# Softmax-branch q and k products at 512 columns, with the add split between ScalarE and VectorE

**Profiler page.** The page is one execution under the profiler, slowest core; times in us unless marked ns, Lnnn a source line. Parts: engine busy times, 40 slices in busy tenths (PEclk is TensorE's granted clock), DMA queues, the critical chain, the costliest instruction groups (busy, mean ns, idle before and its releaser), DMA issues. The chain is left out here.

```text
span 1609.6 us, 21447 instructions
## 1 busy us (share of the span) xinstructions
PE 1564.4 (97%) x8412; PEld 880.9 (55%) x8412; DVE 632.2 (39%) x1181; ACT 496.7 (31%) x791; POOL 291.4 (18%) x179
## 2 busy tenths in 40 slices
PE   9999999999999999999999999999999999999998
PEld 8843333333333333233333233598899888888886
DVE  7842222121212212122121121386576456668752
ACT  6431111111111111111111111366556553467753
POOL 3500000000000000000000000274333324435552
PEclk9999999999999999999999999999999999999999
DMA  9699999999999999999999999644234224556542
GB/s 349 234 376 372 427 427 428 428 426 427 428 426 429 426 428 426 428 428 428 428 429 428 427 428 427 250 158 157 84 115 143 80 105 170 198 169 210 182 184 105
DMA packets 94889, 507.67 MB, mean 315 GB/s; under 512 B 10059, under 2 KB 35448, under 8 KB 70104
## 3 DMA queue, kind: packets, MB, share of 16 engines
q1 hardware_dynamic: 94568, 505.97, 77.9%
q10 hardware_dynamic: 240, 0.55, 0.1%
HBM read 505.46 MB, written 1.05 MB: 315 GB/s over the span
## 5 line engine op out<-in xcount | busy, mean ns | idle before, releaser
L190 POOL TENSOR_TENSOR low<-ring,high 128x1024 fp32r<-128x1024 f32 x81 | 201.2, 2484 | 1259.3 <-ACT high L187 1259.1
L1735 PE MATMUL ps<-ring,x 128*64 128x512 f32 x1536 | 341.9, 595 | 19.5 <-DMA ring<-in_w_up 19.5
L1735 PEld LDWEIGHTS ps<-ring,x 128*64 128x64 f32 x1536 | 106.0, 137 | 251.2 <-issue 208.6
L187 ACT CAST high<-ring 128x1024 fp32r<-128x1024 f32 x162 | 167.6, 1051 | 107.7 <-PE ps L1984 28.9
L1777 PE MATMUL ps<-ring,x 128*64 128x512 f32 x752 | 170.3, 595 | 0.8 <-DVE x L1595 0.8
L190 DVE TENSOR_TENSOR low<-ring,high 128x1024 fp32r<-128x1024 f32 x81 | 106.6, 1316 | 97.9 <-ACT high L187 97.2
L1580 DVE TENSOR_SCALAR hT<-ps 128x512 f32<-128x512 f32 x32 | 22.1, 692 | 295.3 <-PE ps L1735 295.3
L1735 PE MATMUL ps<-extra,x 128*64 128x512 f32 x512 | 114.7, 595 | 5.6 <-DMA extra<-in_w_up 5.6
L1949 PE MATMUL ps<-hTb,high 128*128 128x512 f32 x464 | 116.3, 393 | 0.5 <-PEq L2906 0.5
L1777 PEld LDWEIGHTS ps<-ring,x 128*64 128x64 f32 x752 | 51.8, 137 | 99.1 <-issue 97.8
L1647 ACT COPY gpickT<-ps 128x256 f32<-128x256 f32 x32 | 11.9, 372 | 282.4 <-PE ps L1759 282.4
(11 more groups left out here) (519 smaller groups left out, 2302.1 us busy)
## 6 DMA issues: line engine op xcount, KB each, us to landing
ring<-in_w_down SPq DMA_DIRECT2D x52, 2048.0 KB, 32.6
ring<-in_w_gate SPq DMA_DIRECT2D x48, 2048.0 KB, 31.1
ring<-in_w_up SPq DMA_DIRECT2D x47, 2048.0 KB, 30.9
ring<-in_w_in SPq DMA_DIRECT2D x22, 2048.0 KB, 8.4
extra<-in_w_gate SPq DMA_DIRECT2D x16, 2048.0 KB, 31.5
extra<-in_w_up SPq DMA_DIRECT2D x16, 2048.0 KB, 29.6
extra<-in_w_down SPq DMA_DIRECT2D x14, 2048.0 KB, 34.4
ring<-in_w_up SPq DMA_DIRECT2D x24, 1024.0 KB, 6.5
```

What stands on the lines that cost most here:

```text
L187: eng.copy(hi, self.raw(u)).then_inc(self.sem("high_split"), 1)
L190: eng.tensor_tensor(lo, self.raw(u), hi.bitcast(F32), ALU.subtract).then_inc(self.sem(who + "_split"), 1)
L1735: last = pe.matmul(bank[h * CAP:(h + 1) * CAP, :], xg[:, c, kh, :], w[:, c, h * 512:(h + 1) * 512], start=False, stop=kh == 1 and c == 3)
```

**Timings so far.**

- median of 3 runs: 1613.18 us (1613.13 to 1615.85)
- the profiled execution: 1611.28 us, span 1609.6 us, granted clock 0.998
- PE busy: 1564.4 us (97%)
- VectorE, ScalarE, GpSimd busy: 632.2, 496.7, 291.4 us
- HBM traffic over the span: 315 GB/s; about 428 GB/s in most slices of the expert loop

**Computes.**

```python
proj = jnp.einsum('bsd,de->bse', hn, w_in[l])
(fq, fk, fv, ff, gq, gk, gv, ga, gb, gz, gate_fox, gate_gdn) = split_in(proj)
log_f = jax.nn.log_sigmoid(ff.astype(jnp.float32) + fox_f_bias[l].astype(jnp.float32))
y_fox = fox_attention(fq.reshape(B, S, FOX_HEADS, FOX_HEAD_DIM),
                      fk.reshape(B, S, FOX_HEADS, FOX_HEAD_DIM),
                      fv.reshape(B, S, FOX_HEADS, FOX_HEAD_DIM), log_f)
qkv = jax.nn.silu(causal_dwconv(jnp.concatenate([gq, gk, gv], axis=-1), gdn_conv_w[l]))
...
y = (jax.nn.sigmoid(gate_fox) * jnp.einsum('bse,ed->bsd', y_fox, w_branch_fox[l])
     + jax.nn.sigmoid(gate_gdn) * jnp.einsum('bse,ed->bsd', y_gdn, w_branch_gdn[l]))
```

**Change tried.** The softmax branch's q and k (`fq`, `fk`) use `columns_wide`: eight units in eight banks for each head group instead of four. ScalarE copies the half S:2S of a bank, VectorE then adds the half 0:S and releases the bank; VectorE's casts of those units are made beside the adds. ScalarE casts one unit earlier in the first group's first product (`ahead(5)`). In the first mixer ScalarE takes two of the four evacuations of the normed activations, and two of VectorE's casts move. The first expert leaves out the scatter of the zeroed result and gathers the next expert's rows later; the last expert scatters behind both of its first products.

```diff
@@ first mixer, ScalarE
+            splits.ahead(act, "high", 4)
+            for j in (2, 3):
+                bank = banks.take(act, ("n1", j))
+                for c in (2 * j, 2 * j + 1):
+                    last = act.activation(hT[:, c, :], bank[:, (c % 2) * S:(c % 2 + 1) * S], ACT.Copy, scale=prm1[:, c:c + 1])
+                banks.release(last, ("n1", j))
@@ first mixer, VectorE
-            k.evacuate(v, banks, "n1", prm1[:, 0:8])
+            k.evacuate(v, banks, "n1", prm1[:, 0:8], (0, 1))
@@ experts, TensorE
-                    if final and m == 0:
-                        scatter_before(i)
-                if rnd is None and r == 0:
-                    pe.wait_ge(sem("zeroed"), 2)
-                if not final:
+                if not (rnd is None and r == 0):
                     scatter_before(i)
...
-                if not final:
+                first = rnd is None and r == 0
+                if not final and not first:
                     gather(nxt)
...
+                if final:
+                    keep_busy(pe, bank, ones, 1)
                 bank_moved(pe, AT, i)
...
                     if kh == 0:
                         last.then_inc(sem("first_half_used2"), 1)
-                        if not final:
+                        if first:
+                            gather(nxt)
+                        elif not final:
                             turned(nxt)
                 bank_full(last, DOWN)
+                if first:
+                    turned(nxt)
@@ banks.plan
-                   ("fq", hg, 0), ("fq", hg, 1), *[("ss", hg, j) for j in range(4)], *[("rb", hg, h) for h in range(HG)],
-                   ("fk", hg, 0), ("fk", hg, 1), *[("kq", hg, h) for h in range(HG)],
+                   *[("fq", hg, q) for q in range(4)], *[("ss", hg, j) for j in range(4)], *[("rb", hg, h) for h in range(HG)],
+                   *[("fk", hg, q) for q in range(4)], *[("kq", hg, h) for h in range(HG)],
@@ second mixer, ScalarE
                             if j == 0:
                                 ahead(4)
                                 gate_columns()
+                            else:
+                                ahead(5)
...
-                for j in range(2):
-                    bank = banks.take(act, ("fq", hg, j))
-                    last = act.activation(fqk[:, 0, 2 * j:2 * j + 2, :], bank.rearrange("p (h s) -> p h s", h=2),
-                                          ACT.Copy, scale=float(P) ** -0.5)
-                    banks.release(last, ("fq", hg, j))
+                for q in range(4):
+                    bank = banks.take(act, ("fq", hg, q))
+                    act.activation(fqk[:, 0, q, :], bank[:, S:2 * S], ACT.Copy, scale=float(P) ** -0.5)\
+                        .then_inc(sem("fox_taken"), 1)
@@ second mixer, VectorE
-                units.ahead(v, "low0", UNITS_GROUP * hg + 16)
+                def fox_added(w, a, scale):
+
+                    for q in range(4):
+                        units.ahead(v, "low0", UNITS_GROUP * hg + 12 + 4 * a + q + 1)
+                        bank = banks.take(v, (w, hg, q))
+                        v.wait_ge(sem("fox_taken"), 8 * hg + 4 * a + q + 1)
+                        part = fqk[:, a, q, :]
+                        banks.release(v.scalar_tensor_tensor(part, bank[:, 0:S], scale, part, ALU.mult, ALU.add), (w, hg, q))
+
+                fox_added("fq", 0, float(P) ** -0.5)
                 for h in range(HG):
                     bank = banks.take(v, ("rb", hg, h))
...
+                fox_added("fk", 1, 1.0)
                 for h in range(HG):
                     banks.moved(v, ("rb", hg, h))
@@ second mixer, TensorE
-                both_f(u0 + 12, "fq", hg)
+                columns_wide(pe, units, banks, u0 + 12, [("fq", hg, q) for q in range(4)], hTb)
...
-                both_f(u0 + 16, "fk", hg)
+                columns_wide(pe, units, banks, u0 + 16, [("fk", hg, q) for q in range(4)], hTb)
```

More of the change, by code:

```diff
@@ L1030, in _ @@
             banks.release(last, "gates")
+            splits.ahead(v, "low0", 8)
             banks.moved(v, "gates")
@@ L1037, in _ @@
             v.tensor_tensor(m_parts[:, 1, :], rows[:, M, :], m_parts[:, 0, :].bitcast(F32), ALU.subtract).then_inc(sem("negm"), 1)
-            splits.ahead(v, "low0", 8)
             conv(2)
@@ L1066, in _ @@
                 v.tensor_scalar(inv[:, n, :], tcount[:, :], 1.0 / (2 << n), None, ALU.max).then_inc(sem("inv"), 1)
-            splits.ahead(v, "low0", 16)
+            splits.ahead(v, "low0", 18)
             for t in range(NT):
@@ L1540, in _ @@
             v.tensor_scalar(hot[:, 0, :], ones[0:64, 0:CAP], fold[0:64, 0:1], None, ALU.mult).then_inc(sem("hot"), 1)
-            v.memset(gpickT[:, :, :], 0.0).then_inc(sem("zeroed"), 1)
             for p in range(S // CAP + 1):
@@ L1544, in _ @@
             gathered(0)
-            v.memset(y[:, :], 0.0).then_inc(sem("zeroed"), 1)
             v.wait_ge(sem("top_gates"), 1)
@@ L1724, in expert @@
                     for h in range(2):
-                        pe.matmul(bank[h * CAP:(h + 1) * CAP, :], hot[32 * m:32 * m + 32, r % 2, :],
-                                  btab[32 * m:32 * m + 32, h * 512:(h + 1) * 512], start=True, stop=False)
+                        last = pe.matmul(bank[h * CAP:(h + 1) * CAP, :], hot[32 * m:32 * m + 32, r % 2, :],
+                                         btab[32 * m:32 * m + 32, h * 512:(h + 1) * 512], start=True, stop=False)
+                if rnd is None and r == 0:
+                    last.then_inc(sem("scattered"), 1)
                 bank_moved(pe, G_, i)
@@ L1767, in expert @@
                 bank_full(last, AT)
-                if not final:
+                first = rnd is None and r == 0
+                if not final and not first:
                     gather(nxt)
+                bank = bank_claim(pe, DOWN, i)
+                if final:
+                    keep_busy(pe, bank, ones, 1)
                 bank_moved(pe, AT, i)
-                bank = bank_claim(pe, DOWN, i)
                 for kh in range(2):
@@ L1839, in plan_units @@
     for hg in range(2):
-        for w in ("gq", "gk", "gv", "fq", "fk"):
+        for w in ("gq", "gk", "gv"):
             piece("columns", (None, (w, hg, 0), None, (w, hg, 1)))
+        for w in ("fq", "fk"):
+            piece("columns", [(w, hg, q) for q in range(4)])
         for w in ("fv", "gz"):
@@ L2248, in _ @@
                     act.activation(egb[:, h, :], bank[:, P:S], ACT.Exp).then_inc(sem("egb"), 1)
[L2249 to L2253, removed]
+                for q in range(4):
+                    bank = banks.take(act, ("fk", hg, q))
+                    act.copy(fqk[:, 1, q, :], bank[:, S:2 * S]).then_inc(sem("fox_taken"), 1)
+                    ahead(u0 + 16 + q + 1)
                 for t in range(NT):
@@ L2511, in _ @@
                                            ALU.mult, ALU.mult).then_inc(sem("g_unit"), 1)
-                units.ahead(v, "low0", UNITS_GROUP * hg + 17)
                 v.wait_ge(sem("g_unit"), 4 * hg + 2)
@@ L2532, in _ @@
                     banks.release(last, ("kq", hg, h))
-                    if h == 1:
-                        units.ahead(v, "low0", UNITS_GROUP * hg + 20)
                 for t in range(NT):
@@ L2816, in _ @@
                     banks.filled(last, ("xt", hg, LAST, i))
-                for j in range(2):
-                    banks.moved(pe, ("fq", hg, j))
-                    banks.moved(pe, ("fk", hg, j))
+                for q in range(4):
+                    banks.moved(pe, ("fq", hg, q))
+                    banks.moved(pe, ("fk", hg, q))
                 pe.wait_ge(sem("consts2"), 1)
```

**Forecast.** TensorE, busy almost without a gap, was taken to bound the second mixer. The terms 6.6 − 1.3 − 2.1 − 1.5 − 0.7 gave +1.0 us, little change; predicted 1614.0 us, between 1608.5 and 1618.5.

**After the run.** The kernel now needs 0.59% more time.

The changed kernel takes 1623.77 us (median) against 1613.18 us: 10.6 us more. The ratio is 1.0059, with a 95% interval of 1.0048 to 1.0071. One of the changed kernel's five runs took 2273.0 us, at a granted clock of 0.65, and the ratio is of the fast runs alone. The profiled execution has a span of 1622.1 us (before 1609.6) and a mean granted clock of 0.992 (before 0.998).

What follows compares the result with a forecast made beforehand.

Steps and rivals of the forecast that it cites:

- The new wait: Second mixer, row-broadcast products: TensorE waits for VectorE's q adds some 3.3 us in each head group, 6.6 us more.
- gains elsewhere: Outside the wide products: 2.1 us from a low part's wait, 1.5 from the first expert, 0.7 from the first mixer.
- The early cast: First head group: VectorE starts the gate rows earlier, so TensorE's 2.10 us wait for a low part goes.
- The first expert's scatter: First expert: leaving out the 1.99 us scatter saves 1.5 us, as transfers stand still early in the expert loop.
- The first mixer: First mixer: its changes give perhaps 0.7 us.
- The wide matmuls: Second mixer, q and k: sixteen units take 2.80 us instead of 2.88, 1.3 us less; columns streamed stay the same.
- The k adds: Second mixer: they put off VectorE's next work by one or two us, which the value product is expected to cover.

**Why the prediction was wrong.**

The forecast was 1614.0 us (its sum, 1.0 us on 1613.2, makes 1614.2), no change to speak of, from 1608.5 to 1618.5; measured were 1623.8 us, slower by 0.59% (0.48 to 0.71%).

- **Main cause.** VectorE adds the wide q units in program order, and the order has a cast between the second and the third add. That cast needs ScalarE's, which stands behind four logarithms. So the banks of the last two q units come free late, and TensorE's row-broadcast products wait for them: 4.08 us in the first head group and 3.14 in the second. TensorE's clock then falls to its lower level, and that makes up most of another 5.2 us. With that one cast moved behind the adds the kernel took 1610.6 us, 0.18% below the kernel before, and both waits were gone from the trace: the stretch from the squares' sums to the k·q products took 15.9 us in each group, not 22.3 and 22.0.
- **The new wait: right.** It was forecast from the old position of that cast in the second group at 3.3 us, and doubled to 6.6; it measured 3.14 there, 4.08 in the first group, 7.2 in all. The first group's own rows, with the cast at 1099.40 us and the row-broadcast products done at about 1097.3, give 4.1 by the same working.
- **The step that failed first: the wait was priced as idle time alone.** The sum took nothing for the clock. Behind the two waits the granted clock was 0.54 and 0.50 in windows of 4 us, and the trace of before had held the warning: behind its wait of 2.10 us the clock stood at 0.62 from 1076 to 1080 us. The stretch that holds wait and slow clock is 12.4 us longer, over both groups, than in the kernel with the cast moved, 7.2 of it waiting; most of the other 5.2 us are matmuls at the lower clock (the four k units alone took 12.78 and 13.50 us, not 11.30 and 11.29). Six idle matmuls, their result thrown away, in each wait kept the clock at 1.00 in the second group, and the stretch there was 2.6 us shorter though the bank came free no earlier; with them the kernel took 1619.3 us, a ratio of 1.0035 to the kernel before in place of 1.0059.
- **The step that failed second: 4.3 us of gains elsewhere did not come.** With the q and k products back at 256 columns, so that only the early cast, the first mixer and the experts were changed, the kernel took 1612.7 us beside 1613.4 us, a ratio of 0.9995 (0.9985 to 1.0005). Each term was the length of something removed, and each time another wait took its place. The early cast was to save the wait of 2.10 us for a low part: VectorE did reach the gate rows earlier (the first of their two low parts began at 1078.17 us instead of 1079.62, though the second mixer began 1.8 us later), but the wait came back two units later, at 2.83 us. The first expert's scatter (1.99 us) was counted as 1.5 us: it and the gather had stood where TensorE must wait in any case, and without them it waited 1.57 us for VectorE and 0.83 us for a releaser that the profile does not show; with them put back the time did not move by more than the intervals hide (ratios 0.9979 and 0.9982, each known to 0.001). The first mixer was to give 0.7 us: one wait of 0.46 us went, another of 0.43 us came, for a cast of ScalarE. The unit behind it began 0.87 us earlier, but the granted clock was 0.66 there (1.00 before) and the unit took 1.5 us longer; the first expert's products began at 124.64 us instead of 124.60. So here too the clock took what was gained. All six traces with the new first mixer show it low there, 0.57 to 0.66 from 40 to 44 us; the one trace of the kernel before does not.
- **The wide matmuls: right.** 16 units at 0.08 us were to give 1.3 us. With the cast behind the adds the stretch from the squares' sums to the k·q products, which has four k units in it, took 15.94 us where the kernel before took 16.27: 0.08 us a unit. The times alone could not tell: that kernel was 2.2 us below the one with the narrow products back, 1610.58 and 1612.74 us on the same chip, each known to some 1.6 us by its interval.
- **The k adds: right.** They were to put off VectorE by a time that the value product covers, and no wait of TensorE for them shows in the trace with the cast moved.

Put together: 1.0 us forecast, 0.6 more for the waits, 5.2 for the clock and 3.6 for gains that came to 0.7 instead of 4.3 are 10.4 us; 10.6 were measured. That it comes so near is partly luck, as the 0.7 is known to some 1.6 us only.

**What to carry to other kernels.**

When an engine that frees a bank makes its other work in the same program, ask for each release what stands ahead of it and whom that waits for; a cast that nobody needs yet is put behind the release. Where TensorE is the bound, price a new wait of three or four microseconds above its length (here 7.2 us of waits came to 12.4), since the clock may fall behind it, and look for the granted clock in windows of a few microseconds, not in slices of the page, where it is rounded away. A removed piece of work is a gain only where its place was not already covered by a wait that stays.

**What the runs showed of the hardware that was not expected.**

The page's slices give the clock in tenths as 9 throughout, before and after; while TensorE works, the windows of 4 us show five stretches that fall to 0.50 to 0.66 after and one, to 0.62, before.

Keeping TensorE at work held its clock though the result was thrown away: with six idle matmuls put into each wait for the adds, 2.86 us of them left 0.16 us of waiting and a clock of 1.00 in the second head group, while in the first, with 0.97 us of waiting left, it fell to 0.67. The wait alone does not tell whether it falls. The wait of 1.3 us ahead of the first expert left it at 1.00 in the kernel before and was followed by 0.58 in the changed one. The wait for the first q unit's low part was 2.86 us both in the kernel with the cast moved and in the one with the first expert put back besides; behind it the clock was 0.65 in the first (1084 to 1088 us) and 1.00 in the second, where the eight matmuls that had waited took 1.22 us instead of 1.51.

A VectorE instruction can take many times its length while GpSimd works. In the changed kernel the second low part of the gate rows was 3.58 us long (0.41 us before; 3.58 to 3.60 in all six traces of changed kernels), and by the rows it is what made the early cast's gain go. The timelines of VectorE and GpSimd there:

```profile
1079.16 3.58 DVE L2500 TENSOR_TENSOR both_rows<-xn,both_rows 8x256 fp32r<-8x256 f32 x1
1082.78 1.22 DVE L190 TENSOR_TENSOR low<-ring,high 128x1024 fp32r<-128x1024 f32 x1
...
1078.76 1.38 POOL L2392 CAST sel<-vb 40x1024 fp32r<-40x1024 f32 x1
1080.11 2.36 POOL L190 TENSOR_TENSOR low<-ring,high 128x1024 fp32r<-128x1024 f32 x1
```

It ends at 1082.74 us, just behind GpSimd's at 1082.47, and the cast that TensorE waits for comes next; at 0.41 us it would have let that cast begin some 3 us sooner, about the 2.83 us that TensorE waited (an estimate). In the kernel before another VectorE pair (L2436, the running sums of a row) took 3.06 us beside a GpSimd low part of 1070.22 to 1072.68 us, and 0.85 us in the changed kernel, with no GpSimd work beside it. The Trainium skill's page "SBUF — State Buffer" (SBUF: two separate sides) says that a VectorE instruction with two inputs in SBUF and a GpSimd one that reads SBUF take a shared port pair as an exclusive lock for the whole instruction; the rows fit that if GpSimd held it through both of its instructions, to 1082.47 us. No run took the GpSimd work away, so the cause is argued here and not shown.
